# Second expert layer: gathers for the first eight experts first, with the first expert's gate and up products among them

### What does this kernel compute?

```python
def expert_choice_ffn(h, router_w, w_gate, w_up, w_down):
    B, n, D = h.shape
    cap = EC_CAPACITY * n // N_EXPERTS
    aff = jax.nn.softmax((h @ router_w).astype(F32), axis=-1)
    gate, idx = lax.top_k(jnp.swapaxes(aff, 1, 2), cap)
    xe = jax.vmap(lambda hb, ib: hb[ib])(h, idx)
    a = jnp.einsum('becd,edf->becf', xe, w_gate)
    u = jnp.einsum('becd,edf->becf', xe, w_up)
    ye = jnp.einsum('becf,efd->becd', jax.nn.silu(a) * u, w_down) * gate[..., None].astype(h.dtype)
    return jax.vmap(lambda ib, yb: jnp.zeros((n, D), h.dtype).at[ib.reshape(-1)].add(yb.reshape(-1, D)))(idx, ye)
```

### What does the change do?

In the second layer the list of gathers runs `c` outside and `d` inside, so that the first eight gathers serve experts 0 to 7. The gate and up products of expert 0 (chunks 0 to 3) leave the experts stage and stand among the gathers: chunks 0 and 1 after the four first gathers, chunk 2 after gathers 4 and 5, chunk 3 after gathers 6 and 7. Each waits for the two gathers that it needs to have been copied into `xe_l`. For that the banks `gate` and `up` are held by `moe` across both stages, and the route stage uses them as its `pa` and `pl`. SP issues chunks 9 to 12 inside the route stage, as chunks 0 to 3 are used, ahead of chunk 6, which now waits for 12 gathers in place of 8. `meet_gates` stands ahead of the ninth gather. The first layer takes the same banks under new names and keeps its order.

```diff
+def gate_up_rows(core, banks, xe_l, columns, e, i):
+
+    for kk in range(2):
+        for m in range(2):
+            k = 2 * i + kk
+            for half in range(2):
+                last = core.nc.tensor.matmul(banks[m][64 * half:64 * half + 64, :], xe_l[:, e, k, :], columns(2 * kk + m, FH * half, FH),
+                                             start=(k == 0), stop=(k == KD - 1), tile_position=(0, 64 * half))
+    return last
...
-        pl = st.ps("logits")
+        pa, pl = gate_up
         pr = st.ps("by_expert", 2)
-        pa = st.ps("places")
...
-        gathers = [(d, c, "l") for d in range(KD) for c in range(2)] + ([(d, 0, "c") for d in range(KD)] if ctx else [])
+        gathers = [(d, c, "l") for d in range(KD) for c in range(2)] + [(d, 0, "c") for d in range(KD)] if ctx else [(d, c, "l") for c in range(2) for d in range(KD)]
...
                     core.stream(sp, core.used)
-                    sp.wait_ge(gathered.handle, gathered.at(nl // 2))
+                    for i in range(GU_CHUNKS):
+                        wide.load_next(sp)
+                    sp.wait_ge(gathered.handle, gathered.at(nl - KD // 2))
                     wide.load(sp, WideRing.TOKENS[0])
...
+                def first_expert(i):
+                    if i == 0:
+                        pe.wait_ge(ada.cols_kept.handle, ada.cols_kept.at(part.first + part.n))
+                    for odd in range(2):
+                        pe.wait_ge(kept[odd].handle, kept[odd].at(i + 1))
+                    wide.await_chunk(pe, i)
+                    gate_up_rows(core, gate_up, xe_l, lambda q, first, size: wide.quarter(i, q, first, size), 0, i).then_inc(core.freed.handle, 1)
+
+                if not ctx:
+                    first_expert(0)
+                    first_expert(1)
                 for i in range(4, nl):
-                    if not ctx and i == nl - 2:
+                    if not ctx and i in (6, 8):
+                        first_expert(i // 2 - 1)
+                    if not ctx and i == 8:
                         meet_gates()
...
+    def load_next(self, sp):
+        c = self.next
+        sp.wait_ge(self.core.freed.handle, self.n0 + self.before(c) + 1)
+        self.load(sp, c)
+        self.next = c + 1
...
                 for n, (what, e, i) in enumerate(EXPERT_ORDER):
+                    if not ctx and what == "gu" and e == 0:
+                        continue
```

More of the change, by code:

```diff
@@ L2740, in hyena_stage, with route_stage @@
         st.used = [(s, n) if s is not chain else (chain, links[0]) for s, n in st.used]
-def route_stage(core, layer, ctx, streams, xe_l, xe_c, sp_l, sp_c, gate_rows, gate_c, wide, ada):
+def gate_up_rows(core, banks, xe_l, columns, e, i):
[6 more added lines that the diff above has]
+    return last
+def route_stage(core, layer, ctx, streams, gate_up, xe_l, xe_c, sp_l, sp_c, gate_rows, gate_c, wide, ada):
     nc, ins = core.nc, core.ins
@@ L2771, in route_stage @@
             own_gates = st.sb("own_gates", [2 * E, D])
+        found = pl if ctx else pr
         number = core.slot_number
@@ L2952, in _ @@
                 for j in range(E // 2):
-                    last = nc.tensor.matmul(pl[:, j:j + 1], own_gates[:, j * P:(j + 1) * P], unit[:], start=True, stop=True)
+                    last = nc.tensor.matmul(found[:, j:j + 1], own_gates[:, j * P:(j + 1) * P], unit[:], start=True, stop=True)
                 last.then_inc(gates_found.handle, 1)
@@ L3169, in __init__ @@
         nc = core.nc
-        self.core, self.layer, self.n0 = core, layer, n0
+        self.core, self.layer, self.n0, self.next = core, layer, n0, self.FIRST
         size = KD * CW
@@ L3221, in load @@
             sp.dma_start(self.quarter(c, q, 0, D), src if q < 2 else src.rearrange("p (q n) -> p q n", n=CTX)).then_inc(loaded.handle, 16)
+    def load_next(self, sp):
[3 more added lines that the diff above has]
+        self.next = c + 1
     def load_rest(self, sp):
-        for c in range(self.FIRST, len(EXPERT_ORDER)):
-            sp.wait_ge(self.core.freed.handle, self.n0 + self.before(c) + 1)
-            self.load(sp, c)
+        while self.next < len(EXPERT_ORDER):
+            self.load_next(sp)
     def await_chunk(self, eng, c):
@@ L3272, in scatter_plan, with experts_stage @@
     return plan
-def experts_stage(core, layer, ctx, pick_l, xe_l, xe_c, sp_l, sp_c, gate_rows, gate_c, gate, wide):
+def experts_stage(core, layer, ctx, gate_up_banks, pick_l, xe_l, xe_c, sp_l, sp_c, gate_rows, gate_c, gate, wide):
     nc = core.nc
@@ L3303, in experts_stage @@
             y_low = st.sb("y_low", [P, 2, D], F32R)
-        pg_l, pu_l, py_l, pt = st.ps("pg_l"), st.ps("pu_l"), st.ps("py_l"), st.ps("pt")
+        pg_l, pu_l = gate_up_banks
+        py_l, pt = st.ps("py_l"), st.ps("pt")
         if ctx:
@@ L3361, in lat @@
                     def lat():
[L3362 to L3367, removed]
+                        return gate_up_rows(core, gate_up_banks, xe_l, lambda q, first, size: columns(n, q, first, size), e, i)
                     def context():
@@ L3628, in moe @@
     with Stage(core, "moe") as st:
+        gate_up = st.ps("gate"), st.ps("up")
         xe_l = st.sb("xe_l", [P, N_EXP, KD, CAP_L])
@@ L3639, in moe @@
         wide = None if ctx else WideRing(core, st, layer, core.used + MOD_ROUTE[layer], rows)
-        pick_l = route_stage(core, layer, ctx, streams, xe_l, xe_c, sp_l, sp_c, gate_rows, gate_c, wide, ada)
-        experts_stage(core, layer, ctx, pick_l, xe_l, xe_c, sp_l, sp_c, gate_rows, gate_c, gate, wide)
+        pick_l = route_stage(core, layer, ctx, streams, gate_up, xe_l, xe_c, sp_l, sp_c, gate_rows, gate_c, wide, ada)
+        experts_stage(core, layer, ctx, gate_up, pick_l, xe_l, xe_c, sp_l, sp_c, gate_rows, gate_c, gate, wide)
 def attention_layer(core, gate, streams, ada):
```

4 lines of the change are left out of this document (2 added, 2 removed).

### What does the profiler show before the change?

The page is one execution under the profiler, slowest core; times in us unless marked ns, Lnnn a source line. Parts: engine busy times, 40 slices in busy tenths (PEclk is TensorE's granted clock), DMA queues, the critical chain, the costliest instruction groups (busy, mean ns, idle before and its releaser), DMA issues. The chain is left out here.

```text
span 2737.2 us, 36739 instructions
## 1 busy us (share of the span) xinstructions
PE 2563.9 (94%) x15392; PEld 1595.8 (58%) x15392; DVE 1188.4 (43%) x2248; ACT 770.3 (28%) x1590; POOL 3.5 (0%) x26
## 2 busy tenths in 40 slices
PE   8989999999999999978999999999999979988887
PEld 7856788787677877755533344344767754322222
DVE  4456533433887877876101111113556451111113
ACT  4345333333432222123111111113347531101002
POOL 0000000000000000000000000000000000000000
PEclk9989999999999999988999999999999989999999
DMA  5332222222210111033599999997230167999996
GB/s 198 118 124 93 93 105 111 93 92 77 91 33 32 49 43 68 1 139 154 221 382 353 347 349 345 348 341 296 97 154 2 65 243 323 428 428 428 428 428 269
DMA packets 52603, 546.70 MB, mean 200 GB/s; under 512 B 6063, under 2 KB 14263, under 8 KB 19928
## 3 DMA queue, kind: packets, MB, share of 16 engines
q1 hardware_dynamic: 52440, 544.37, 50.9%
HBM read 542.25 MB, written 2.10 MB: 199 GB/s over the span
## 5 line engine op out<-in xcount | busy, mean ns | idle before, releaser
L3603 DVE SCALAR_TENSOR_TENSOR residual<-experts_psc,mod,residual 128x512 f32<-128x512 f32 (+1 forms) x102 | 73.0, 718 | 422.2 <-PE experts_psc L3456 354.9
L3365 PE MATMUL experts_pg_l<-ring,moe_xe_l 128*64 128x512 f32 x728 | 191.5, 604 | 13.8 <-DMA ring<-in_moe_gu 9.5
L3365 PE MATMUL experts_pu_l<-ring,moe_xe_l 128*64 128x512 f32 x728 | 187.4, 592 | 0.0
L3386 PE MATMUL experts_py_l<-ring,experts_turn_l 128*64 128x512 f32 x752 | 170.9, 597 | 13.3 <-DMA ring<-in_moe_down 10.9
L3512 ACT ACTIVATE experts_act_l<-experts_pg_l 128x512 f32<-128x512 f32 x32 | 19.1, 597 | 398.2 <-PE experts_pu_l L3365 398.2
L3588 DVE TENSOR_TENSOR experts_y_low<-experts_py_l,experts_y_whole 64x512 fp32r<-64x512 f32 x64 | 44.0, 688 | 193.7 <-ACT experts_y_whole L3529 172.7
L3386 PEld LDWEIGHTS experts_py_l<-ring,experts_turn_l 128*64 128x64 f32 x752 | 51.7, 137 | 117.2 <-issue 97.8
L3577 DVE SCALAR_TENSOR_TENSOR experts_hid_l<-experts_act_l,moe_gate_rows,experts_pu_l 128x512 f32<-128x512 f32 x32 | 23.9, 747 | 219.5 <-ACT experts_act_l L3512 219.5
L3365 PEld LDWEIGHTS experts_pu_l<-ring,moe_xe_l 128*64 128x64 f32 x728 | 52.9, 137 | 103.3 <-issue 103.3
L3529 ACT CAST experts_y_whole<-experts_py_l 128x512 fp32r<-128x512 f32 x32 | 18.7, 586 | 309.4 <-PE experts_py_l L3386 309.4
L865 PE MATMUL down_acc<-down_u_hi,down_w_hi 128*128 128x512 f32 x256 | 100.4, 392 | 3.7 <-DVE down_w_lo L911 3.7
(11 more groups left out here) (621 smaller groups left out, 5417.9 us busy)
## 6 DMA issues: line engine op xcount, KB each, us to landing
ring<-in_moe_gu SPq DMA_DIRECT2D x91, 2048.0 KB, 9.2
ring<-in_moe_down SPq DMA_DIRECT2D x47, 2048.0 KB, 9.4
ring<-in_ada_w SPq DMA_DIRECT2D x24, 2048.0 KB, 8.0
moe_wide_early<-in_moe_gu SPq DMA_DIRECT2D x9, 2048.0 KB, 30.5
normed<-in_moe_gu SPq DMA_DIRECT2D x9, 2048.0 KB, 30.5
ring<-in_w_up SPq DMA_DIRECT2D x8, 2048.0 KB, 7.9
ring<-in_w_down SPq DMA_DIRECT2D x8, 2048.0 KB, 7.9
moe_wide_low<-in_moe_gu SPq DMA_DIRECT2D x8, 2048.0 KB, 30.5
```

The lines of the kernel that those rows point to most:

```text
L3365: last = nc.tensor.matmul((pg_l, pu_l)[m][64 * half:64 * half + 64, :], xe_l[:, e, k, :], columns(n, 2 * kk + m, FH * half, FH), start=(k ...
L3386: last = nc.tensor.matmul(py_l[64 * half:64 * half + 64, :], turn_l[:, c, i, :], columns(n, c, FH * half, FH), start=(f == 0), stop=(f == ...
L3603: nc.vector.scalar_tensor_tensor(out=x[:, d, c0:c0 + n], in0=banks[bank][:, 0:n], scalar=gate[j][:, d:d + 1], in1=x[:, d, c0:c0 + n], op0= ...
```

### How fast was the old version?

| what | value |
|---|---|
| median of 3 runs | 2741.43 us |
| the runs | 2737.9 to 2746.37 us |
| the profiled execution | span of 2737.2 us from its first to its last instruction |
| PE busy | 2563.9 us, 94% of the span |
| DMA queue | 544.37 MB, 50.9% of 16 engines' span |

### Faster or slower?

New time over old: 1.0020, so close to no change.

The change is 0.2% slower: 2746.81 us (median of 20 runs) against 2742.61 for the kernel before, ratio 1.0020 with a 95% interval of 1.0013 to 1.0028, which is 3.6 to 7.7 us. The forecast was 4.8 us more than before, 2746.2 against the median of 2741.43 that was known then; against 2742.61 the same 4.8 us make 2747.4.

What follows compares the result with a forecast made beforehand. The end was taken as bound by the transfer stream starting at chunk 14, which waits for PE to use chunk 7. 0.13 + 2.06 + 1.01 = 3.20 us, with the clock 4.8, gave 2746.2 us; range 2737 to 2752.

Steps and rivals of the forecast that it cites:

- the stream starts at the issue of chunk 14, which waits for chunk 7, and everything behind it only moves: Second expert layer: 82 chunks of 4.9 us, 402 us of full transfers, follow chunk 14, so PE's delay reaches the end.
- Wait ahead of chunk 0: Among the gathers, PE waits for DVE's copies of the first two gathers before expert 0's first product: 0.13 us.
- Waits ahead of chunks 2 and 3: Among the gathers, PE waits for the copy of the gather it has just ended: 1.03 us, twice, 2.06 us.
- The chain at the border: Between route and experts stages, ACT's table load loses the cover of expert 0's products: 5.77 us against 4.76, cost 1.01.
- The clock: Behind the 5.8 us border of the stages, PE's clock falls to half for about 3 us: 1.6 us lost.
- Loads: Chunks 9 to 12 loaded some 20 us earlier into an idle queue gain nothing, and chunk 7 is in time: 0.
- length decides: The new border, 5.8 us, is longer than all that kept the clock up, so the clock falls there.
- The stream starts earlier: Rival: four loads of 4.9 us leave the transfer-bound stage for the gathers' idle queue: 19.6 us gained, 2721.8 us; 6%.
- PE's way gets shorter: Rival: the border's waits of 1.06 and 1.56 us go if its work lies beside the last gathers: 2738.8 us; 6%.
- The clock stays up: Rival: no fall to half clock behind the border, so the cost is 3.2 us alone, 2744.6 us; 20%.
- The clock falls among the gathers: Rival: each wait of 1.03 us also brings 1.5 to 1.8 us at half clock: up to 8.6, 2750.0 us; 10%.

Runs made afterwards that it cites:

- loads late: The change with chunks 9 to 12 loaded in the experts stage behind chunk 7, not among the gathers: 2752.47 us, 1.0041 to the kernel before.
- tokens last: The kernel of "all three" with other memory places, chunk 14 waiting for chunk 6 instead of chunk 7: 2737.33 us, 0.9988 to the kernel before.
- the extra products: The change plus 48 matmuls nobody reads, behind chunk 5 (2766.59 us, 1.0096 to before) or, in another kernel, behind chunk 70 (2748.41 us, 1.0034).
- copies hidden: The change with each of expert 0's products one gather later, so a whole gather covers the copy they wait for: one run, 2744.3 us.
- Table early: The change with SiLU's table loaded on ACT among the gathers by an activation of one element: one run, 2746.51 us.
- spread late: The change with the turns of pick_l, and DVE's rest of expert 0's result, moved behind chunk 9: 2742.65 us, 1.0008 to the kernel before.
- chain in gathers: The change with gates found after the twelfth gather and expert 0's SiLU and product made during the last four gathers: 2744.46 us, 1.0007 to before.
- busy border: The change plus unread matmuls, 4 behind finding the gates and 10 at the start of the experts stage: one run, 2752.47 us.
- before, spread late: The kernel before with the turns of pick_l moved behind chunk 9: 2739.18 us, 0.9989 to the kernel before.
- all three: The change with "copies hidden", "chain in gathers" and "spread late" together: 2736.83 us, 0.9990 to the kernel before.

### Why was the prediction right?

**The bound.** In the twelve kernels whose chunk 14 meets an empty queue (before and change among them, "loads late" and "tokens last" not), chunk 14 is issued anywhere from 2302.5 to 2331.7 us, and the end follows 433.1 to 436.5 us later. So the step "the stream starts at the issue of chunk 14, which waits for chunk 7, and everything behind it only moves" is shown from both sides by the extra products. The 3.4 us of scatter belong to the single execution, not to the change; the 1.6 us by which the two profiled spans differ more than chunk 14 does lie in it. SP's issues show where it comes up: up to 2391 us they run 5.7 us behind those of before, from 2406 on 7.3 (2391.34 - 2385.60, 2406.01 - 2398.68). Why the stream lost it was not found.

**The terms**, against 4.8 us:

- Wait ahead of chunk 0: 0.24 (0.13 predicted). PE starts 0.95 us after the copy's start (2244.08 - 2243.13), the fifth gather of before 0.71 after it.
- Waits ahead of chunks 2 and 3: 0.99 each (1.03), as 2255.89 - (2254.67 + 0.23). The profile names "issue" and not DVE's copy as their releaser; that a gather between makes them vanish ("copies hidden") shows that it is the copy.
- The chain at the border: 2290.09 - 2284.31 = 5.78 us (5.77), so 1.02 more than before. "Table early" shortens it by 1.27 us, so the table load was indeed uncovered.
- The clock: 4.92 - 3.58 = 1.34 us (1.6, bounds 0 to 1.8).
- Loads: 0, as predicted: chunk 7 was issued at 2284.41 and first used at 2304.81, some 20 us later, and PE waited for no weight. "Loads late" shows what the early loads are for: to be gone when chunk 14 comes.
- Left over are 5.36 - 4.58 = 0.78 us that no term had. 0.60 of it is PE's way back from products, three times. Behind chunk 1, the return that is shown, 0.99 us lie between the last row of products and the first gather matmul in place of the 0.86 between rows of products, and 0.34 to the next matmul in place of 0.23, so 0.24; behind chunk 2 it is 0.23, behind chunk 3, where PE meets the gates, 0.13. The other 0.18 was not placed. The early loads are not the cause: without them ("loads late") finding the gates starts 41.15 us after the first copy, with them 41.18.

The mechanism was right; that the sum came so close is in part luck. 0.78 us were missing from it, and the clock, 0.26 too large here, came out anywhere between 1.34 and 2.28 in other executions. By the medians the change costs 4.2 us, by the ratio 5.5.

**The step that was weaker than it read** is "length decides" for the clock. That a border of 5.8 us brings the fall held in all six profiles that have it unshortened (the change, "loads late", both extra kernels, "spread late", "copies hidden"): it took 1.34, 1.78, 1.79, 1.66, 1.35 and 2.28 us, counted on chunk 4 as above; the upper bound of 1.8 was too low. But the 3.0 us of before, read as safe from one execution, lost 1.3 us in another (2.36 - 1.05), and the clock fell in a stretch without a gap too ("chain in gathers"). So the term is a difference: the kernel before pays it in some executions as well. The Trainium skill, "TensorE: Matmul & The Clock Gate", section "Why this matters for your kernels", warns of long idle gaps between bursts; the border of the change, with 3.84 us, agrees, and so does "busy border", where the gap was filled. Its row on gaps says nothing of "chain in gathers", where there was none, nor of "before, spread late", where PE stood for 1.06 us.

**The rivals.** "The stream starts earlier" fell with chunk 14 at 2308.50, and "tokens last" shows that closing the hole by other places is not worth its 4.5 us either. "PE's way gets shorter" fell as the change stands; made on purpose ("chain in gathers") it gives 1.8 us. "The clock stays up" fell. "The clock falls among the gathers" fell too: 1.00 through both waits of 0.99 us (the two stretches from 2248 to 2268 above).

### What carries over to other kernels?

When a stage ends by a full transfer stream, find the load that starts it and price only what stands ahead of that load: work behind it is free as far as slack goes (20.8 us of PE cost 1.6 to 3.8, not clear of noise), work ahead is paid in full. Filling an idle queue early gains nothing where a place, and not the queue, is what the next load waits for. Moving work to where its input has just been made turns hidden copies into waits, and moving it away from a table load that it covered uncovers that load; put one independent piece of work between.

### What did the runs show of the hardware?

- Behind sixteen one-column matmuls, 1.94 us with PE busy before, in and after them, the granted clock fell from 1.00 to 0.50 for 3 us ("chain in gathers"); in "all three" the same rows left it at 1.00. A fall after one and the same border cost 1.34 to 2.28 us, in six kernels with one profile each. In "table early" the border was 1.27 us shorter and the loss behind it 1.06 us larger.
- A product into one half of the array's columns, with no partner in the other, costs as much time as two in both halves: 0.43 us a row in "busy border", 20.82 / 96 = 0.217 with halves in turn. The Trainium skill, "TensorE: Matmul & The Clock Gate", section "Why this matters for your kernels", says that outputs in distinct column groups run at the same time, and the trace agrees.
- The way back from 64-row products to gathers cost PE 0.24 and 0.23 us at the two places in the change, which no engine's wait shows.
